# Weights as the stationary operand in the hidden products of a two-block transformer, with the ends of its stages split by token halves

**Profiler page.** The page is one execution under the profiler, slowest core; times in us unless marked ns, Lnnn a source line. Parts: engine busy times, 40 slices in busy tenths (PEclk is TensorE's granted clock), DMA queues, the critical chain, the costliest instruction groups (busy, mean ns, idle before and its releaser), DMA issues.

```text
span 1352.2 us, 16396 instructions
## 1 busy us (share of the span) xinstructions
PE 1318.8 (98%) x6611; PEld 1086.1 (80%) x6611; DVE 927.8 (69%) x1023; ACT 661.6 (49%) x928; POOL 28.4 (2%) x56
## 2 busy tenths in 40 slices
PE   8999999999999999999999999999999999999998
PEld 8987577788887888888788888788888887788887
DVE  5277888775658776677876667966666786744444
ACT  5345865645456333335533335753334566644442
POOL 2200010000000000000000000000000000000000
PEclk9999999999999999999999999999999999999999
DMA  9997668877775677874677784597777633455551
GB/s 254 244 312 248 184 209 323 293 282 276 271 289 203 244 273 279 279 279 170 227 263 280 273 311 170 170 308 272 254 277 280 223 125 96 155 187 187 187 187 62
DMA packets 162762, 317.98 MB, mean 235 GB/s; under 512 B 7128, under 2 KB 108944, under 8 KB 153472
## 3 DMA queue, kind: packets, MB, share of 16 engines
q1 hardware_dynamic: 158800, 305.44, 65.9%
q0 software_dynamic: 3712, 11.45, 3.3%
q10 hardware_dynamic: 176, 0.05, 0.0%
HBM read 314.56 MB, written 1.84 MB: 234 GB/s over the span
## 4 chain that ended last, share of the span: by engine, by line
PE 85%; DVE 7%; ACT 4%; DMA 2%; issue 1%; ACTq 0%; SPq 0%; DVEq 0%
PE bank L733 26%; PE bank L735 26%; PE bank L734 26%; DMA raw<-in_w_in 2%; PE bank L831 2%; DVE full L1949 2%; PE bank L754 1%; ACT whi L1374 1%; DVE wlo L1853 1%; DVE xt L1937 1%; DVE mix L1935 1%; PE bank L781 1%; PE bank L1089 0%; PE bank L757 0%; ACT mix L1390 0%
## 5 line engine op out<-in xcount | busy, mean ns | idle before, releaser
L1853 DVE TENSOR_TENSOR wlo<-raw,whi 128x2048 fp32r<-128x2048 f32 x202 | 462.6, 2291 | 244.7 <-ACT whi L1374 244.5
L1374 ACT ACTIVATE whi<-raw 128x2048 fp32r<-128x2048 f32 x205 | 392.3, 1914 | 208.6 <-PE bank L735 174.8
L733 PE MATMUL bank<-whi,uhi 128*128 128x512 f32 (+2 forms) x1168 | 455.3, 390 | 7.8 <-DVE ulo L1962 5.1
L735 PE MATMUL bank<-whi,ulo 128*128 128x512 f32 (+2 forms) x1168 | 447.0, 383 | 0.0
L734 PE MATMUL bank<-wlo,uhi 128*128 128x512 f32 (+2 forms) x1168 | 445.6, 381 | 0.0
L733 PEld LDWEIGHTS bank<-whi,uhi 128*128 128x128 f32 x1168 | 220.6, 189 | 54.2 <-issue 12.6
L735 PEld LDWEIGHTS bank<-whi,ulo 128*128 128x128 f32 x1168 | 220.2, 188 | 43.6
L734 PEld LDWEIGHTS bank<-wlo,uhi 128*128 128x128 f32 x1168 | 220.9, 189 | 41.0 <-issue 0.5
L733 PE MATMUL bank<-whi,hsplit 128*128 128x512 f32 (+1 forms) x512 | 200.8, 392 | 0.0
L735 PE MATMUL bank<-whi,hsplit 128*128 128x512 f32 (+1 forms) x512 | 198.5, 388 | 0.0
L734 PE MATMUL bank<-wlo,hsplit 128*128 128x512 f32 (+1 forms) x512 | 198.3, 387 | 0.0
(11 more groups left out here) (263 smaller groups left out, 946.4 us busy)
## 6 DMA issues: line engine op xcount, KB each, us to landing
raw<-in_ffn_w_in SPq DMA_DIRECT2D x176, 512.0 KB, 4.9
ada<-in_ada_w SPq DMA_DIRECT2D x72, 1024.0 KB, 7.4
raw<-in_ffn_w_out SPq DMA_DIRECT2D x44, 1024.0 KB, 5.1
raw<-in_w_in SPq DMA_DIRECT2D x16, 1024.0 KB, 10.1
raw<-in_w_mlp_in SPq DMA_DIRECT2D x16, 1024.0 KB, 6.9
raw<-in_w_mlp_out SPq DMA_DIRECT2D x16, 1024.0 KB, 5.0
ada<-in_kv_ada_w SPq DMA_DIRECT2D x8, 1024.0 KB, 7.3
raw<-in_w_kv SPq DMA_DIRECT2D x8, 1024.0 KB, 5.2
```

Of the source, the lines that this page charges most:

```text
L733: nc.tensor.matmul(o, sh, mh, start=start, stop=False, skip_group_check=skip)
L735: return nc.tensor.matmul(o, sl, mh, start=False, stop=stop, skip_group_check=skip)
L1374: ins = nc.scalar.activation(whi[:, ring(n), :], raw[:, ring(n), :], ACT.Copy)
L1853: ins = nc.vector.tensor_tensor(wlo[:, ring(n), :], raw[:, ring(n), :], whi[:, ring(n), :].bitcast(F32), ALU.subtract)
```

**Timings so far.**

| what | value |
|---|---|
| median of 3 runs | 1351.31 us (1350.66 to 1353.59) |
| profiled execution: time, span | 1354.33 us, 1352.2 us |
| granted TensorE clock, mean | 0.996 of full speed |
| TensorE matmul busy (PE) | 1318.8 us, 98% |
| TensorE weight load busy (PEld) | 1086.1 us, 80% |
| VectorE busy (DVE) | 927.8 us, 69% |
| ScalarE busy (ACT) | 661.6 us, 49% |
| HBM read | 314.56 MB, 234 GB/s over the span |

**Computes.**

```python
# first block, MLP ("mlp")
u = rms_norm(h, norm_mlp_pre[l])
f = jnp.square(jax.nn.relu(u @ w_mlp_in[l])) @ w_mlp_out[l]
h = h + rms_norm(f, norm_mlp_post[l])

# second block: four gated stages ("ffn0" to "ffn3")
def swiglu(h, w_in, w_out):
    gu = h @ w_in
    g, u = jnp.split(gu, 2, axis=-1)
    return (jax.nn.silu(g) * u) @ w_out
x = x + MACARON_WEIGHT * (1.0 + g)[:, None, :] * swiglu(h, ffn_w_in[layer, i], ffn_w_out[layer, i])

# second block, attention output ("wo")
y = att.transpose(0, 2, 1, 3).reshape(B, T, D) @ w_o[j]
```

**Patch.** In every chunk but a stage's first, a "g" slot now loads the weights as the stationary operand and moves the 256 tokens (`hidden_slot`). The hidden values come out with features on partitions, and `turn_h` is called only for the first chunk of each stage. ScalarE and VectorE split the later pieces straight from `mix` (`h_of`). The gate half of a chunk is in bank 4 and the linear half in bank 5. In the gated stages the last two "d" slots run by token halves: both slots for the first 128 tokens, then both for the others. The last two slots of `wo` do the same. At the boundaries behind these stages, the order of the ScalarE and VectorE work changes too.

```diff
+        def h_of(p):
+            if p in TURNED:
+                return bank[6][:]
+            return mix[:, 512 * (p % 2):512 * (p % 2) + 512] if p < 2 * MLP_N else mix[:, 512:1024]
...
+            def hidden_slot(n, q):
+                pe.wait_ge(lo_done, n + 1)
+                wh, wl = v4(whi, n), v4(wlo, n)
+                for f in range(4):
+                    o = bank[4 + f // 2][:, (f % 2) * T:(f % 2 + 1) * T]
+                    m = slice(f * P, (f + 1) * P)
+                    for k in range(4):
+                        kk = 4 * q + k
+                        ins = mm3(o, wh[:, k, m], wl[:, k, m], uhi[:, kk, :], ulo[:, kk, :],
+                                  kk == 0 and f % 2 == 0, kk == KT - 1, skip=True)
+                ins.then_inc(pe_done, 1)
+                piece(n)
...
             # mlp, i in 1 to 7
-                u_slot(b + MLP_AT["g", i, 0], 0, o)
-                turn_h(2 * i - 2, i - 1, hf5, 0)
-                u_slot(b + MLP_AT["g", i, 1], 1, o)
-                turn_h(2 * i - 1, i - 1, hf5, 256)
+                hidden_slot(b + MLP_AT["g", i, 0], 0)
+                if i == 1:
+                    turn_h(0, 0, hf5, 0)
+                hidden_slot(b + MLP_AT["g", i, 1], 1)
+                if i == 1:
+                    turn_h(1, 0, hf5, 256)
                 down(b + MLP_AT["d", i - 1, 0], 2 * i - 2, first=i == 1)
-                if i == MLP_N - 1:
-                    turn_h(2 * i, i, hf5, 0)
                 down(b + MLP_AT["d", i - 1, 1], 2 * i - 1)
             i = MLP_N - 1
-            turn_h(2 * i + 1, i, hf5, 256)
...
             # ffn, i in 1 to 10
-                    u_slot(b + FFN_AT["g", i, 0], 0, o)
+                    hidden_slot(b + FFN_AT["g", i, 0], 0)
...
-                    turn_h(p0 + i - 1, c0 + i - 1, hf2, 0)
-                    u_slot(b + FFN_AT["g", i, 1], 1, o)
+                    if i == 1:
+                        turn_h(p0, c0, hf2, 0)
+                    hidden_slot(b + FFN_AT["g", i, 1], 1)
...
-                down_wait(n, p0 + i - 1)
-                down_half(n, p0 + i - 1, 0, False)
-                turn_h(p0 + i, c0 + i, hf2, 0)
-                down_half(n, p0 + i - 1, 1, False).then_inc(pe_done, 1)
-                piece(n)
-                down_last(b + FFN_AT["d", i, 0], p0 + i)
+                last, p = b + FFN_AT["d", i, 0], p0 + i
+                for t in range(2):
+                    if t == 0:
+                        down_wait(n, p - 1)
+                    ins = down_half(n, p - 1, t, False)
+                    if t:
+                        ins.then_inc(pe_done, 1)
+                    else:
+                        down_wait(last, p)
+                    for c in range(2):
+                        down_part(last, p, t, c, False, True).then_inc(pe_done if t and c else f_ready, 1)
...
             # wo
-            for q in range(4):
...
+            for q, t in ((0, 0), (0, 1), (1, 0), (1, 1), (2, 0), (3, 0), (2, 1), (3, 1)):
...
             # ScalarE, turn(v, n): the boundary
-                if v != 1:
+                if v == 2:
                     conv(n + 1)
                 if normed:
                     post(v)
                 norm(v, 0)
+                if v > 2:
+                    conv(n + 1)
...
             # VectorE, turn(v, n, g, shift): the boundary
+                if v > 2:
+                    add_x(v, 0, 0)
+                    add_x(v, 0, 1)
+                    add_x(v, 1, 0)
+                    if v == 6:
+                        take_window(6, parts=(0,))
+                    make_full(v, 0, g, shift)
+                    u_low(v, 0, parts=(0,))
+                    add_x(v, 1, 1)
+                    u_low(v, 0, parts=(1,))
+                else:
+                    if v == 2:
+                        conv(n + 1)
+                    add_all(v)
+                    make_full(v, 0, g, shift)
+                    u_low(v, 0)
...
             # VectorE, the boundary behind ffn0
             add_half(3, 0)
+            pool_input(0)
             conv(n + 1)
-            pool_input(0)
             add_half(3, 1)
```

More of the change, by code:

```diff
@@ L511, in build @@
                   "ffn3": 2 * MLP_N + 3 * FFN_N}
+        TURNED = {0: 1, 1: 2}
+        for name in ("ffn0", "ffn1", "ffn2", "ffn3"):
+            TURNED[PIECE0[name]] = len(TURNED) + 1
+        def h_of(p):
+            if p in TURNED:
+                return bank[6][:]
+            return mix[:, 512 * (p % 2):512 * (p % 2) + 512] if p < 2 * MLP_N else mix[:, 512:1024]
         PIECE_SLOT = [START["mlp"] + MLP_AT["d", i, q] for i in range(MLP_N) for q in range(2)]
@@ L1171, in _ @@
             for i in range(1, MLP_N):
-                o = [hidden_bank("mlp", i, t) for t in range(2)]
                 if i == 1:
@@ L1201, in ffn @@
                 for i in range(1, FFN_N):
-                    o = [hidden_bank(name, i, t) for t in range(2)]
                     if i > 1:
@@ L1341, in _ @@
                       lambda u: None, lambda u: True, lambda u: True, last_heads)
-            for q in range(4):
[L1343 to L1351, removed]
+            n = START["wo"]
+            for q, t in ((0, 0), (0, 1), (1, 0), (1, 1), (2, 0), (3, 0), (2, 1), (3, 1)):
+                if t == 0:
+                    pe.wait_ge(lo_done, n + q + 1)
+                    pe.wait_ge(o_lo, 4 + q + 1)
+                for c in range(2):
+                    ins = out_part(n + q, 2 * q, t, c, bank[4:8], q == 0, q == 3)
+                    if q == 3 and not (t and c):
+                        ins.then_inc(f_ready, 1)
+                if t:
+                    ins.then_inc(pe_done, 1)
             ffn("ffn3", 7)
@@ L1614, in h_high @@
             def h_high(p):
-                act.wait_ge(h_turned, p + 1)
+                if p in TURNED:
+                    act.wait_ge(h_turned, TURNED[p])
+                elif p < 2 * MLP_N:
+                    act.wait_ge(h_full, p + 1)
+                else:
+                    act.wait_ge(h_full, 2 * (p - MLP_N + 1))
                 if p >= 2:
                     act.wait_ge(pe_done, PIECE_SLOT[p - 2] + 1)
-                nc.scalar.activation(hb(p)[0], bank[6][:], ACT.Copy).then_inc(h_hi, 1)
+                nc.scalar.activation(hb(p)[0], h_of(p), ACT.Copy).then_inc(h_hi, 1)
             def take_hidden(i):
                 act.wait_ge(pe_done, START["mlp"] + MLP_AT["g", i, 1] + 1)
+                if i > 1:
+                    act.wait_ge(h_lo, 2 * i)
                 for t in range(2):
@@ L1647, in ffn @@
                         for t in range(2):
-                            nc.scalar.activation(act_g[:, t, :], hidden_bank(name, i, t)[:, 0:256],
-                                                 ACT.Silu).then_inc(g_act, 1)
+                            gate = bank[4][:, t * T:(t + 1) * T] if i else hidden_bank(name, i, t)[:, 0:256]
+                            nc.scalar.activation(act_g[:, t, :], gate, ACT.Silu).then_inc(g_act, 1)
+                        if i == FFN_N - 1:
+                            h_high(p0 + i)
                     conv(b + at + 3)
-                h_high(p0 + FFN_N - 1)
                 nc.scalar.preload_act_table_set(LN_EXP)
@@ L1656, in _ @@
             n = START["pool"]
-            conv(n + 1)
             for t in range(2):
+                if t:
+                    conv(n + 1)
                 for c in range(2):
@@ L1956, in make_full, with u_low @@
                     affine(full, t, c, g, shift, u_full)
-            def u_low(e, t):
-                for c in range(2):
+            def u_low(e, t, parts=(0, 1)):
+                for c in parts:
                     dve.wait_ge(u_hi, 4 * e + 2 * t + c + 1)
@@ L2222, in h_low @@
                 dve.wait_ge(h_hi, p + 1)
-                nc.vector.tensor_tensor(hb(p)[1], bank[6][:], hb(p)[0].bitcast(F32), ALU.subtract).then_inc(h_lo, 1)
+                nc.vector.tensor_tensor(hb(p)[1], h_of(p), hb(p)[0].bitcast(F32), ALU.subtract).then_inc(h_lo, 1)
             for at, (kind, i, q) in enumerate(MLP_ORDER[:-2]):
@@ L2252, in ffn @@
                         for t in range(2):
+                            if i > 1 and t == 0:
+                                dve.wait_ge(h_lo, p0 + i)
                             dve.wait_ge(g_act, g0 + 2 * i + t + 1)
-                            nc.vector.tensor_tensor(hf2[:, t, :], act_g[:, t, :], hidden_bank(name, i, t)[:, 256:512],
-                                                    ALU.mult).then_inc(h_full, 1)
+                            lin = bank[5][:, t * T:(t + 1) * T] if i else hidden_bank(name, i, t)[:, 256:512]
+                            nc.vector.tensor_tensor(hf2[:, t, :], act_g[:, t, :], lin, ALU.mult).then_inc(h_full, 1)
                         if i == FFN_N - 1:
```

**Effect.** Slower: a run takes 0.98% more time than it did.

The changed kernel takes 1366.18 us (median of 4 runs, 1364.53 to 1368.10) against 1352.38 us for the kernel before: a ratio of 1.0098, 95% interval 1.0084 to 1.0113. It is slower, by 13.8 us where 3.7 were forecast (1355 less the 1351.31 us known then), and outside the range of 1346 to 1363 us.

A forecast was written before the change was run, and what follows sets the result against it. TensorE's issue time was taken as the bound. To the 1351.31 us known then came +28.2 us for 94 slots, -23.8 us for 54 transposed pieces and -0.5 us for the boundaries: 1355 us, range 1346 to 1363 us.

The forecast's parts named there:

- the sign: Whole kernel: slower, by 3.7 us; chance 0.53 for slower by over 0.2%.
- The products inside the stages: Feed-forward stages: 94 slots at 0.30 us more, +28.2 us, less 54 transposed pieces at 0.44 us, -23.8 us; net +4.4 us.
- The boundaries: Four stage boundaries: -0.5 us together; 1 to 2 us won into pool stage and ffn3, hardly any help at the others.
- The token halves: Ends of stages: the first half of a stage's result can arrive some 2.8 us sooner.
- The strongest way to the other side: All four boundaries 2 to 3 us shorter each, some 9 us, giving 1347 us; chances 0.2 faster, 0.27 within 0.2%.

**Why the forecast had the sign right and the size wrong.**

The main cause of the 13.8 us is an order of instructions at one boundary, that from the first gated stage into the pool stage: ScalarE's rounding of a weight slot moved behind two copies, and VectorE's part of that slot behind the pool input. With that order put into the kernel of before, and nothing else, the time rose from 1352.47 to 1361.31 us, by 8.8 us (ratio 1.0066). With it taken out of the changed kernel, 0.98% of loss became 0.41%. The rest of the loss is the new hidden products: 4.8 us (ratio 1.0039) when they were put in alone. The two shares add up to 13.6 us of 13.8; each is known to 2 or 3 us, so that the sum comes so close is partly luck.

*The products inside the stages* were forecast right within what the runs can tell. A "g" slot of 48 matmuls of 256 columns was put at 5.76 us against 5.46 us for 24 of 512, so +28.2 us over 94 slots, less 23.8 us for 54 transposed pieces: +4.4 us. Measured alone they cost 4.8 us, and a chunk of a gated stage went from 16.98 to 17.08 us where the sum asked for 0.16 more. The rate came from a stage that already used the form. Halving the columns leaves a cost per matmul: 2 x 0.120 less 0.2275 is 12.5 ns for each matmul added (the forecast wrote some 14; its sum doesn't use the figure). The page "TensorE: Matmul & The Clock Gate" of the Trainium skill, in the section "Wait — 56ns, not 53.3ns?", gives about 2.5 ns as that fixed cost once the clock is up, by which a slot would have been only 0.06 us dearer, an estimate. This case's rows show five times that, and they decide.

*The boundaries* are the step that failed. The forecast said that into the pool stage and the last gated stage "some 1 to 2 us should be won" and put all boundaries together at -0.5 us. The pool boundary alone lost 6.64 us in the profile (19.23 to 25.87 us), and with the old order put back it still lost 0.75 (19.98 us). The forecast followed the data, the first half of the stage's result some 2.8 us sooner, and not the order in which each engine must take its instructions; the new order at this boundary had no price in its sum. The diff had moved one weight rounding of ScalarE behind two copies that wait for TensorE, and the matching half of VectorE's work stood ahead of the second half's additions and of the low part that TensorE waits for. VectorE idled 4.08 us before its part of that one slot, with the data of its next additions ready, and TensorE idled 6.43 us. With only that rounding ahead of the two copies, VectorE's wait was gone, TensorE's was 2.25 us, and 5 us came back (1366.18 to 1361.13 us). The same page of the Trainium skill, in its section "Architectural detail: the array is 16× 32×32, not 1× 128×128", says that ScalarE and VectorE take their queues strictly in order; the 4.08 us agree.

*The clock* was left out of the forecast. Behind that idle stretch of 6.43 us TensorE ran at 0.50 of full speed (1.2 GHz), with matmuls 0.213 us apart instead of 0.120. Filled with idle transposes, the stretch kept the clock at 1.00, the boundary went from 25.87 to 23.89 us, and the median fell by 2.1 us (1366.18 to 1364.05 us, with intervals that overlap). So the clock is a consequence worth some 2 us, and not the main cause.

*The token halves* were to let the first half of a stage's result arrive some 2.8 us sooner. At the pool boundary that gain was lost again even in the old order, which the forecast didn't see: by halves, a weight slot is free only after the second half of the tokens, so the rounding that takes its place started 2.54 us ahead of the end of TensorE's work on the stage and not 5.32, and VectorE, with the first half queued behind its part of it, waited 1.95 us. In the times the halves show nothing: with the pool order put back the ratio was 1.0041, against 1.0039 for the new products alone, with intervals that would hide 2 to 3 us. In the traces of these two runs the pool boundary loses 0.74 us by the halves and the order that goes with them, that into the keys and values 0.86 and that into the queries 0.65, and the one into the last gated stage wins 0.67 where 1 to 2 us were forecast: together some 1.6 us lost without the pool order, where the forecast had 0.5 won. Into the keys and values the first half did not start sooner, as argued, and in the changed kernel the second half's transposes came 9.40 instead of 8.61 us after the sums had begun, which is 0.8 us later and not over a microsecond. No run changed one of these three boundaries by itself.

The strongest way to the other side, that the sooner half shortens each of the four boundaries by 2 to 3 us, did not happen at any: the best of them won 0.67 us.

**What to carry to other kernels.**

When a change moves an instruction in an in-order queue, write down what stands behind it and what each of those waits for: a weight conversion whose product comes some twenty microseconds later (here it ended at 632.25 us and TensorE used it at 653.73) can hold up the small operation that the busiest engine needs next. Half of a result that arrives sooner is worth nothing until every queue on the way takes that half sooner, and the order that brings it may hold a buffer for as long as it gains. And before the operands of a matmul are exchanged, multiply the spacing of the narrower form, from a stage that already uses it, by the number of matmuls: here it outweighed the transposes that it saved.

**What the runs showed of the hardware.**

In one trace the clock fell while TensorE was at work again. With the rounding ahead of the two copies, TensorE waited only 2.25 us, its matmuls resumed at 631.99 us at 1.00, and only then the granted clock went to 0.50 (0.72 on average from 633 to 634 us, 0.50 from 634 to 636). In the changed kernel it had fallen before the end of the longer wait (0.83 on average from 632 to 634 us, the matmuls at 635.65). So the price of a wait of 2.25 us can come after it. With the old order put back the waits at this boundary were 1.29, 0.23 and 0.46 us, and the clock stayed at 1.00. In the wait of 6.43 us idle transposes, 56 of them about 0.11 us apart, did keep it at 1.00.
